# Attention scores: the sink column written by VectorE, and two mask matmuls made one

### What does this kernel compute?

```python
def attend_block(start):                      # BLOCK = 128 queries, window +-128
    ...
    valid = (jnp.abs(qpos[:, None] - kpos[None, :]) <= WINDOW) & (kpos >= 0) & (kpos < n)
    s_loc = jnp.einsum("bqhgd,bkhd->bhgqk", qb, kb).astype(jnp.float32)
    s_loc = jnp.where(valid, s_loc, NEG_INF)                      # 384 local keys
    s_ctx = jnp.einsum("bqhgd,bchd->bhgqc", qb, kc).astype(jnp.float32)   # 256 context keys
    sinks = jnp.broadcast_to(sink_logit, s_ctx.shape[:-1] + (1,))         # one score per head
    p = jax.nn.softmax(jnp.concatenate([s_ctx, s_loc, sinks], axis=-1), axis=-1)
    return (jnp.einsum("bhgqc,bchd->bqhgd", p[..., :n_ctx], vc)
            + jnp.einsum("bhgqk,bkhd->bqhgd", p[..., n_ctx:n_ctx + span], vb))
```

### What does the change do?

The mask tile becomes three variants (inner, first, last query tile) of two blocks of 128 columns. One matmul of 256 columns adds both blocks, its output being the first and the third 128 columns of the local scores. The matmul that wrote the sink column is gone, and so is the preparation of its operand; VectorE copies the head's sink into the column of PSUM once the scores are there, waits for that write, and then takes the maximum. `apart` is an increment of a semaphore that nobody waits for.

```diff
--- before.py
+++ after.py
@@ -584,11 +584,9 @@
         row_rg = sb("row_rg", [P, d.D])
         row_rb = sb("row_rb", [P, d.D])
         router = sb("router", [P, d.KD, d.E])
-        mask = sb("mask", [P, 3, P], BF16)
+
+        mask = sb("mask", [P, 3, 2, P], BF16)
         sink = sb("sink", [P, d.H])
-        sink_part = [sb(f"sink_part{n}", [P, d.H], BF16) for n in range(3)]
-        sink_key = sb("sink_key", [P, d.H], BF16)
-        ones = sb("ones3", [P, P], BF16)
         neg_max = [sb(f"neg_max{b}", [P, HG]) for b in range(2)]
         total = [sb(f"total{g}", [P, HG]) for g in range(G)]
         inv = [sb(f"inv{g}", [P, HG]) for g in range(G)]
@@ -609,7 +607,7 @@
 
         rows_loaded, rows_mid, rows_ready = sem("rows_loaded"), sem("rows_mid"), sem("rows_ready")
         sink_loaded = sem("sink_loaded")
-        masks_made, sink_ready, half_made = sem("masks_made"), sem("sink_ready"), sem("half_made")
+        masks_made, sink_put, half_made = sem("masks_made"), sem("sink_put"), sem("half_made")
         router_loaded = sem("router_loaded")
         wo_loaded, wo_hi_done, wo_lo_done = sem("wo_loaded"), sem("wo_hi_done"), sem("wo_lo_done")
         qk_loaded = [sem(f"qk_loaded{b}") for b in range(2)]
@@ -712,15 +710,17 @@
         @block.gpsimd
         def _(pool):
             pool.memset(minus_half[:], -0.5).then_inc(half_made, 1)
-            pool.memset(mask[:, 0:2, :], 0.0).then_inc(masks_made, 1)
-            pool.memset(mask[:, 2, :], NEG).then_inc(masks_made, 1)
-            pool.memset(ones[:], 1.0).then_inc(masks_made, 1)
+            pool.memset(mask[:], 0.0).then_inc(masks_made, 1)
             pool.wait_ge(masks_made, 1)
-
-            pool.affine_select(out=mask[:, 0, :], in_=mask[:, 0, :], compare_op=ALU.is_ge, fill=NEG, base=0,
-                               pattern=[[1, P]], channel_multiplier=-1).then_inc(masks_made, 1)
-            pool.affine_select(out=mask[:, 1, :], in_=mask[:, 1, :], compare_op=ALU.is_ge, fill=NEG, base=0,
-                               pattern=[[-1, P]], channel_multiplier=1).then_inc(masks_made, 1)
+            pool.memset(mask[:, 1, 0, :], NEG).then_inc(masks_made, 1)
+            pool.memset(mask[:, 2, 1, :], NEG).then_inc(masks_made, 1)
+
+            for v in (0, 2):
+                pool.affine_select(out=mask[:, v, 0, :], in_=mask[:, v, 0, :], compare_op=ALU.is_ge, fill=NEG, base=0,
+                                   pattern=[[1, P]], channel_multiplier=-1).then_inc(masks_made, 1)
+            for v in (0, 1):
+                pool.affine_select(out=mask[:, v, 1, :], in_=mask[:, v, 1, :], compare_op=ALU.is_ge, fill=NEG, base=0,
+                                   pattern=[[-1, P]], channel_multiplier=1).then_inc(masks_made, 1)
 
             def body(i):
                 for g in range(G):
@@ -832,15 +832,6 @@
         def _(dve):
             dve.wait_ge(sink_loaded, 16)
 
-            dve.memset(sink_key[:], 0.0).then_inc(sink_ready, 1)
-            for n in range(3):
-                dve.tensor_copy(sink_part[n][:], sink[:]).then_inc(sink_ready, 1)
-                dve.wait_ge(sink_ready, 3 * n + 2 if n else 2)
-                dve.tensor_copy(sink_key[32 * n:32 * n + 1, :], sink_part[n][32 * n:32 * n + 1, :]).then_inc(sink_ready, 1)
-                if n < 2:
-                    dve.tensor_tensor(sink[:], sink[:], sink_part[n][:], ALU.subtract).then_inc(sink_ready, 1)
-                    dve.wait_ge(sink_ready, 3 * n + 4)
-
             def prepare_rows():
 
                 dve.wait_ge(rows_loaded, 80)
@@ -867,8 +858,12 @@
             def score_max(i, g, h):
                 n = 16 * i + HG * g + h
                 dve.wait_ge(scored, n + 1)
+                column = HG * g + h
+                dve.tensor_copy(ps_s[h % 2][:, C1:C1 + 1], sink[:, column:column + 1]).then_inc(sink_put, 1)
                 if h == 0:
                     wait(dve, expd, HG * (4 * i + g - 1))
+                dve.wait_ge(sink_put, n + 1)
+                apart(dve, const["carried"])
                 dve.tensor_reduce(neg_max[g % 2][:, h:h + 1], ps_s[h % 2][:, W0:C1 + 1], AX_X, ALU.max,
                                   negate=True).then_inc(maxed, 1)
 
@@ -959,8 +954,7 @@
 
         @block.tensor
         def _(pe):
-            pe.wait_ge(masks_made, 5)
-            pe.wait_ge(sink_ready, 9)
+            pe.wait_ge(masks_made, 7)
 
             def scores(i, g, h):
                 n = 16 * i + HG * g + h
@@ -970,14 +964,11 @@
                 wait(pe, expd, n - 1)
                 for part in range(2):
                     pe.matmul(s[:, W0:W1], q[:, h, :], k[:, part, :], start=(part == 0), stop=False)
-                left = 2 if isinstance(i, int) and i == 0 else 0
-                right = 2 if isinstance(i, int) and i == NT - 1 else 1
-                pe.matmul(s[:, W0:W0 + P], const["ident_bf"][:], mask[:, left, :], start=False, stop=False)
-                pe.matmul(s[:, W1 - P:W1], const["ident_bf"][:], mask[:, right, :], start=False, stop=True)
+                variant = {0: 1, NT - 1: 2}.get(i, 0) if isinstance(i, int) else 0
+                pe.matmul(s[:, W0:W1].rearrange("p (b n) -> p b n", n=P)[:, 0:3:2, :], const["ident_bf"][:], mask[:, variant],
+                          start=False, stop=True)
                 for part in range(2):
-                    pe.matmul(s[:, W1:C1], q[:, h, :], k_ctx[:, g, part, :], start=(part == 0), stop=(part == 1))
-                column = HG * g + h
-                last = pe.matmul(s[:, C1:C1 + 1], ones[:], sink_key[:, column:column + 1], start=True, stop=True)
+                    last = pe.matmul(s[:, W1:C1], q[:, h, :], k_ctx[:, g, part, :], start=(part == 0), stop=(part == 1))
                 last.then_inc(scored, 1)
 
             def turn(i, g, j):
```

### Where does the old version spend its time?

The page is one execution under the profiler, slowest core; times in us unless marked ns, Lnnn a source line. Parts: engine busy times, 40 slices in busy tenths (PEclk is TensorE's granted clock), DMA queues, the critical chain, the costliest instruction groups (busy, mean ns, idle before and its releaser), DMA issues. The chain is left out here.

```text
span 3736.9 us, 49071 instructions
## 1 busy us (share of the span) xinstructions
PE 3451.0 (92%) x17312; PEld 2752.4 (74%) x17312; DVE 2050.6 (55%) x2332; ACT 1497.7 (40%) x1834; POOL 784.0 (21%) x590
## 2 busy tenths in 40 slices
PE   4999779999999839999999999999999999999990
PEld 1888657777777628888888888888888888888870
DVE  2555466666666545555555555555555555555546
ACT  1223255555555414344344344333333333333331
POOL 2343125555555520000000000000000000000005
PEclk8999889999999959999999999999999999999995
DMA  7345532333333234656656656656656656656525
GB/s 243 125 160 172 180 91 88 102 97 98 92 101 98 72 124 169 203 180 202 203 180 204 203 180 205 203 180 204 203 180 204 203 180 204 203 180 204 195 98 196
DMA packets 339617, 617.37 MB, mean 165 GB/s; under 512 B 17988, under 2 KB 104036, under 8 KB 337508
## 3 DMA queue, kind: packets, MB, share of 16 engines
q1 hardware_dynamic: 313448, 569.69, 44.9%
q0 software_dynamic: 9216, 33.82, 4.1%
q10 hardware_dynamic: 16896, 13.11, 1.2%
HBM read 543.54 MB, written 73.04 MB: 165 GB/s over the span
## 5 line engine op out<-in xcount | busy, mean ns | idle before, releaser
L1118 DVE TENSOR_TENSOR w_lo<-raw,w_hi 128x2048 fp32r<-128x2048 f32 x384 | 880.1, 2292 | 1048.2 <-ACT w_hi L1115 1048.2
L1115 ACT ACTIVATE w_hi<-raw 128x2048 fp32r<-128x2048 f32 x384 | 735.5, 1915 | 1349.7 <-PE ps_a L1563 715.5
L1391 POOL DMA_INDIRECT res_scr<-y,index_out x32 | 73.0, 2282 | 1846.9 <-DVE y L1440 1726.8
L1563 PE MATMUL ps_b<-w_hi,xt_hi 128*128 128x512 f32 x1024 | 408.4, 399 | 0.0
L1563 PE MATMUL ps_a<-w_hi,xt_hi 128*128 128x512 f32 x1024 | 405.8, 396 | 0.0
L1563 PE MATMUL ps_a<-w_lo,xt_hi 128*128 128x512 f32 x1024 | 404.5, 395 | 0.0
L1563 PE MATMUL ps_b<-w_lo,xt_hi 128*128 128x512 f32 x1024 | 404.4, 395 | 0.0
L1563 PE MATMUL ps_a<-w_hi,xt_lo 128*128 128x512 f32 x1024 | 404.4, 395 | 0.0
L1563 PE MATMUL ps_b<-w_hi,xt_lo 128*128 128x512 f32 x1024 | 404.2, 395 | 0.0
L886 DVE TENSOR_TENSOR pt_lo<-ps_pt,pt_hi 128x512 fp32r<-128x512 f32 x320 | 219.3, 689 | 154.0 <-ACT pt_hi L788 152.1
L872 DVE TENSOR_REDUCE neg_max<-ps_s 128x1 f32<-128x641 f32 x256 | 209.9, 820 | 118.3 <-PE ps_s L980 118.1
(11 more groups left out here) (220 smaller groups left out, 6305.2 us busy)
## 6 DMA issues: line engine op xcount, KB each, us to landing
raw<-in_moe_w SPq DMA_DIRECT2D x192, 2048.0 KB, 8.0
k_in<-kt_scr SPq DMA_DIRECT2D x64, 384.0 KB, 4.2
ada_raw<-in_ada_w SPq DMA_DIRECT2D x16, 1024.0 KB
qt_scr<-qt_out SPq DMA_DIRECT2D x16, 1024.0 KB, 4.6
q_in<-qt_scr SPq DMA_DIRECT2D x64, 256.0 KB, 3.6
v_in<-v_scr SPq DMA_DIRECT2D x64, 192.0 KB, 3.7
ada_raw<-in_ada_w SPq DMA_DIRECT2D x4, 2048.0 KB, 17.4
x_in<-in_x SPq DMA_DIRECT2D x16, 512.0 KB, 5.7
```

What stands on the lines that cost most here:

```text
L1115: eng.activation(self.w_hi[b][:], src, ACT.Copy).then_inc(self.w_hi_done, 1)
L1118: eng.tensor_tensor(self.w_lo[b][:], src, self.w_hi[b][:].bitcast(F32), ALU.subtract).then_inc(self.w_lo_done, 1)
L1391: pool.indirect_dma_start(scratch["res"], bass.IndirectOffsetOnAxis(ap=index_out[s][:], axis=0), y[:, s, :], None, compute_op=ALU.add).the ...
L1563: last = pe.matmul(acc[:, s, :], x[:, k0 + k, rows], w[b][:, k, :], start=(first and k == 0 and i == 0), stop=(stop and k == KH - 1 and i ...
```

### How long did it take before?

| what | value |
|---|---|
| profiled execution, its own time | 3738.6 us |
| span of the profile | 3736.9 us |
| granted TensorE clock over the span | 0.963 |
| scores on TensorE, first and last start | 449.2 to 1270.1 us |
| 600 to 1200 us: busy TensorE / VectorE / ScalarE / GpSimd | 579.08 / 393.25 / 338.23 / 329.53 us |
| granted clock in that stretch | 1.00 |
| maximum of a head on VectorE (128x641) | 818 ns median, x256 |
| exponential of a head on ScalarE | 792 ns median, x256 |
| mask matmuls, 128 columns each | 229 and 219 ns median, x256 each |
| sink matmul, 1 column | 177 ns median, x256 |

### What happened to the run time?

New time over old: 1.0043, so close to no change.

The changed kernel takes 3754.68 us (median of 5 runs, 3752.30 to 3758.15) beside 3739.05 us before (3737.51 to 3739.59): a ratio of 1.0043, 95% interval 1.003 to 1.0056, 15.6 us more. The profiled execution took 3752.3 us (3738.6 before).

The account below looks back on a forecast made before the run. The prediction took TensorE to bound the attention stage (busy 579.08 of 600 us). It summed -38 us saved on TensorE and +31 us given back at the join to -7 us: 3731 us, range 3711 to 3755.

Parts of the forecast that it names:

- The saving, 0.15 us per head times 256, 38 us: Attention stage, TensorE: dropping the sink matmul and merging the masks saves 38 us over 256 heads, if all on the path.
- the predicted change of -7 us: Whole kernel: 38 us saved on TensorE less 31 us given back at the join, within a wide band.
- What TensorE saves per head: Score block of each head: 0.12 us from the missing sink matmul and an estimated 0.03 us from merging the masks.
- The cost of one copy: VectorE, per head: copy, wait for its own write and semaphore instruction take 0.33 us, 84 us in all.
- 0.33 - 0.15 = 0.18 us: First head of each group: the join freeing the output accumulator comes this much later, copy cost less TensorE's saving.
- Most falls into idle time of VectorE: VectorE in attention: most of the copies' 84 us costs nothing, except at each group's first head, ahead of the join.
- 31 us given back at the join: Join in each of 64 groups: 0.18 us delay plus 0.30 us lost saving of the first two heads, 31 us.
- The counter-case of 3752 us: 32 groups with gating and statistics: four copies each delay VectorE's later halves, 42 us, half on the path, making +14 us.

### Why was the prediction wrong?

The prediction was 3731 us, a little faster; measured were 3754.68 us against 3739.05 us, slower by 0.43%. The range of 3711 to 3755 us held it by a hair, the direction was wrong.

**The main cause.** VectorE's copy of the sink into PSUM and the wait for that write cost 33.4 us, and TensorE's shorter score blocks bring only 17.3 us. Both are measured: with the copy and the wait taken out of the loop (every head then uses one of two sinks written once) the changed kernel took 3721.32 us, against 3738.65 us before and 3754.68 us with them. Most of the cost falls in two of a tile's four groups, those in which TensorE has no output matmuls. With both masks merged and the sink matmul everywhere the kernel took 3730.36 us; with the sink written by VectorE in those two groups alone it took 3758.08 us, in the other two alone 3728.67 us.

**The saving, 0.15 us per head times 256, 38 us "if all of it were on the path": the step that failed.** The condition was dropped, and the sum took all 38 us. Only 17.3 us were there to be had, although TensorE saved more per head than foreseen (0.19 us, 49 us in all). Cut at the first value matmul of each group, a tile has four stretches of four heads, of which two hold output matmuls. In each of the two without them four heads save 0.76 us on TensorE, and the stretch became 0.08 us shorter, since TensorE waits there for VectorE and ScalarE; the other two became 0.45 and 0.42 us shorter. The reason given was that TensorE bounds the stage, busy for 579.08 of 600 us. That share is an average over stretches with different limits, and it contains latency: a matmul is booked for 0.48 us where the next one starts 0.31 us later. Of the 22.6 us between the predicted change of -7 us and the measured one of +15.6 us, about 20.7 us are this term.

**What TensorE saves per head: right kind, too small.** The prediction had 0.15 us (0.12 for the sink matmul, 0.03 for merging the masks, the latter an estimate from no row); the timeline shows 0.19 us, since the masks are worth 0.06. The 0.12 us come about in the matmul behind: it begins 0.04 us after its own weight load does (a load of 0.20 us) and 0.11 us after it where the sink matmul is gone, and its follower comes 0.31 us later and not 0.23 us. That the load sets this distance fits, but no run tests it. The Trainium skill, "TensorE: Matmul & The Clock Gate", section "LDWEIGHTS (loading the stationary operand)", gives P / 1.2 ns for P columns, by an estimate 107 ns for these 128. The trace agrees for the bf16 load of the sink matmul, 0.10 us, and not for the f32 load behind it, 0.20 us, and there the measurement decides.

**The cost of one copy: right.** Predicted 0.33 us from a dependent pair of small operations; the maximum starts 0.31 us behind the copy. What was set against it was too much: of TensorE's saving only 0.08 us lies ahead of the end of the scores, so for a head for which VectorE had been idle the maximum came 0.22 us later, and not 0.33 - 0.15 = 0.18 us.

**"Most falls into idle time of VectorE", with 31 us given back at the join: right in size, by luck, and wrong in place.** The copies gave back 33.4 us. The prediction charged each of the four groups of a tile 0.48 us, at the join that stands behind the first head. Measured between the kernels with and without the copy, the four stretches of a tile, in the order from group 3 to 0, 0 to 1, 1 to 2 and 2 to 3, lose 0.21, 0.18, 0.96 and 0.63 us. In the first two, with output matmuls, the copies do fall mostly into idle time; the wait for the join was 8.4 us in 500 us before, 13.8 us with the shorter score blocks alone and 17.4 us with the copies. In the third VectorE runs almost without a gap from the join through gating and statistics; each copy moves everything behind it by 0.31 us, and TensorE waits 0.66 us for a low part of the probabilities that it did not wait for. In the fourth VectorE has gaps, but its late maximum makes ScalarE's exponential late by 0.55 us, and with it the release of the scores' slot and the join.

**The counter-case of 3752 us.** The prediction's strongest way to the other side were the 32 groups with gating and statistics, in which the copies would push VectorE's later halves onto TensorE's path. It had the mechanism of the stretch from group 1 to 2. The stretch from 2 to 3 has neither gating nor statistics and lost 0.63 us, and the one from 0 to 1, which has both, lost only 0.18 us, so its nearness to 3754.68 us is in part luck; it also rests on the 38 us.

**The wait or the copy.** With the copy kept and the maximum taken without the sink column, so that nothing on VectorE waits for the write, the kernel took 3732.05 us: the wait is 22.6 us of the 33.4 and the copy, with ScalarE's wait for it, 10.7. The wait is needed as the kernel stands: the Trainium skill, "VectorE: DVE Perf Modes", section "The DRAIN you can't avoid", says that the flush between two VectorE operations doesn't make a read of what the first one wrote safe without a semaphore. No run here read the copy without it.

**The masks.** The merged mask matmul is a gain by itself: alone it took the kernel to 3730.36 us, 0.9978 of before (0.9968 to 0.9988). It was the other half of the change that lost, 3760.18 us alone.

### What carries over to other kernels?

Before work is moved from the busiest engine to one that is "only 55% busy", cut the loop's period into its stretches and find in each what the busiest engine waits for: here the same exchange of matmuls for copies cost 27.7 us in two groups and gained 1.7 us in the other two. Do the same for the saving: of 49 us less work on TensorE 17.3 us came off the kernel. Price a small dependent operation by the distance to its reader (0.31 us here), not by its own duration (0.15 us). Putting other work of that engine between the two may hide the distance; no run here tried it. Two halves of a change that act on different engines are worth timing apart: one of these was a gain of 0.2%, the other a loss of 0.6%.

### What was not expected?

A one-column matmul with weights of its own cost TensorE 0.12 us, three times the 0.04 us between its start and the next one's; the rest stood behind the matmul after it. With all 256 of them gone beside merged masks, and no copy in their place, the kernel fell from 3730.36 to 3721.32 us, by 9.0 us and not by 0.12 x 256 = 31 us.

The granted TensorE clock left its full level inside the changed kernel's attention, which in the kernel before it doesn't between 600 and 1200 us. Windows of the changed kernel (length, busy us of the five engines, granted clock, DMA share, GB/s), the same place in two tiles:

```profile
733.40:738.80 5.40, 5.40 (x31) 4.12 (x30) 4.05 (x9) 2.85 (x6) 3.88 (x5) 0.68 0.40 127
785.80:791.20 5.40, 4.87 (x32) 3.49 (x32) 4.55 (x11) 3.25 (x7) 4.09 (x4) 1.00 0.50 149
```

The mean of 0.68 in the first is a mixture of the levels 2.4 and 1.2 GHz. It begins right behind three waits of TensorE of 0.67, 0.30 and 0.23 us for VectorE and ScalarE. Waits of this size stand at the same place of the other tiles, where the clock stayed at its full level, so what decides between them is not shown. The tile with it took 53.4 us in place of 52.4; two of the twelve tile periods read from the profiled run had one, so about 2 of its 13.7 us, and none of the twelve of the kernel before. The changed kernel with its two mask matmuls apart had one such tile. The changed kernel's times spread wider than those before (5.9 us against 2.1), and its longest execution, 3758.15 us, shows a granted clock of 0.960 over the span where the two shortest show 0.964; where in the kernel that clock was lost can't be told from one trace.
